# First projection chunk of a two-layer trunk, fed k tile by k tile with both token blocks in one instruction

## What was changed

The transposed x is laid out by k tile, both token blocks side by side, so that one ACT and one DVE instruction of 256 elements do what two of 128 did. The first weight tile comes as two transfers of 256 columns, and its matmuls are 256 columns wide. Tiles 2 and 3 of the first unit are separate transfers and separate splits. For each k tile PE does high by high, low by high and high by low, each for both blocks. Six small matmuls on zeros run at the start where eight did.

```diff
-WARM_UP = 8
+WARM_UP = 6
+            def x_at(k):
+                return PRE_N + k * SEQ
@@ sync
             turned(0)
             turned(1)
             turned(2)
-            sp.dma_start(piece(raw, 0, 1), weights(0, 0)[:, FIRST_TILES:HALF, :]).then_inc(raw_landed[0].sem, 16)
+            first_tile(2, tile_landed[2])
+            first_tile(3, raw_landed[0].sem)
             turned(3)
@@ tensor, opening
+                    for c in range(2):
+                        part = slice(c * SPLIT, (c + 1) * SPLIT)
+                        pe.wait_ge(corner_hi[c], 1)
+                        pe.wait_ge(turned_hi, 1)
+                        for b in range(BLOCKS):
+                            step(h_hi, w_hi, b, [0], part=part)
+                        pe.wait_ge(turned_lo, 1)
+                        for b in range(BLOCKS):
+                            step(h_lo, w_hi, b, [0], part=part)
+                        pe.wait_ge(corner_lo, c + 1)
+                        for b in range(BLOCKS):
+                            step(h_hi, w_lo, b, [0], part=part)
+                    for k in range(1, SINGLE):
+                        pe.wait_ge(turned_hi, k + 1)
...
+                        for b in range(BLOCKS):
+                            step(h_hi, w_hi, b, [k])
+                        pe.wait_ge(turned_lo, k + 1)
+                        for b in range(BLOCKS):
+                            step(h_lo, w_hi, b, [k])
...
+                        for b in range(BLOCKS):
+                            mm = step(h_hi, w_lo, b, [k])
@@ scalar
-            def turned_tile(b, k):
-                return act.activation(h_hi[:, k, b * P:(b + 1) * P], xt[:, x_at(b, k):x_at(b, k) + P], ACT.Copy, scale=pre[:, 0, k:k + 1])
+            def turned(k):
+                act.activation(h_hi[:, k, :], xt[:, x_at(k):x_at(k + 1)], ACT.Copy, scale=pre[:, 0, k:k + 1]).then_inc(turned_hi, 1)
...
-            act.dma_start(tile(raw, 0), weights(0, 0)[:, 0:1, :]).then_inc(tile_landed[0], 16)
+            for c in range(2):
+                act.dma_start(corner(raw, c), w_in[0, 0:P, c * SPLIT:(c + 1) * SPLIT]).then_inc(corner_landed[c], 16)
@@ vector
+            def low_turned(k):
+                dve.wait_ge(turned_hi, k + 1)
+                dve.scalar_tensor_tensor(out=h_lo[:, k, :], in0=xt[:, x_at(k):x_at(k + 1)], scalar=pre[:, 0, k:k + 1],
+                                         in1=h_hi[:, k, :].bitcast(F32), op0=ALU.mult, op1=ALU.subtract).then_inc(turned_lo, 1)
...
+            dve.wait_ge(corner_landed[0], 16)
+            dve.tensor_copy(corner(w_hi, 0), corner(raw, 0)).then_inc(corner_hi[0], 1)
+            low_turned(0)
+            low(lambda ring: corner(ring, 0), corner_hi[0], 1, corner_lo)
+            low(lambda ring: corner(ring, 1), corner_hi[1], 1, corner_lo)
```

More of the change, by code:

```diff
@@ L33 @@
 FIRST_TILES = 2
+SINGLE = 4
 SPLIT = WIDTH // 2
@@ L186, in build_trunk @@
         lo_done = count("lo_done", UNITS)
-        tile_landed = [sem(f"tile_landed{k}") for k in range(FIRST_TILES)]
-        tile_hi = [sem(f"tile_hi{k}") for k in range(FIRST_TILES)]
-        tile_lo = sem("tile_lo")
+        corner_landed = [sem(f"corner_landed{c}") for c in range(2)]
+        corner_hi = [sem(f"corner_hi{c}") for c in range(2)]
+        corner_lo = sem("corner_lo")
+        tile_landed = {k: sem(f"tile_landed{k}") for k in range(1, SINGLE - 1)}
+        tile_hi, tile_lo = sem("tile_hi"), sem("tile_lo")
         piece_landed, piece_hi, piece_lo = sem("piece_landed"), sem("piece_hi"), sem("piece_lo")
@@ L273, in build_trunk, with corner @@
         pos_i, frq = xt[:, DEPTH * KT + DEPTH:FREQ_AT].bitcast(I32), xt[:, FREQ_AT:PRE_N]
-        def x_at(b, k):
-            return PRE_N + ((k // FIRST_TILES * BLOCKS + b) * FIRST_TILES + k % FIRST_TILES) * P
+        def x_at(k):
+            return PRE_N + k * SEQ
         def tile(ring, k):
             return ring[:, 0, k:k + 1, :]
+        def corner(ring, c):
+            return ring[:, 0, 0, c * SPLIT:(c + 1) * SPLIT]
         def piece(ring, u, i):
@@ L291, in _, with first_tile @@
         def _(sp):
-            cuts = [0, x_at(1, 0)] + [x_at(0, FIRST_TILES * q) for q in range(1, 4)] + [XT_N]
+            cuts = [0, x_at(1)] + [x_at(FIRST_TILES * q) for q in range(1, 4)] + [XT_N]
             def turned(i):
                 sp.dma_start(xt[:, cuts[i]:cuts[i + 1]], x_t[:, cuts[i]:cuts[i + 1]]).then_inc(xt_landed[i], 16)
+            def first_tile(k, landed):
+                sp.dma_start(tile(raw, k), weights(0, 0)[:, k:k + 1, :]).then_inc(landed, 16)
             turned(0)
@@ L402, in opening, with step @@
                 def opening():
-                    def step(x, w, b, ks, stop=False):
+                    def step(x, w, b, ks, stop=False, part=slice(0, WIDTH)):
                         for k in ks:
-                            mm = pe.matmul(A[b][:, :], x[:, k, b * P:(b + 1) * P], w[:, k // HALF, k % HALF, :],
-                                           start=x is h_hi and w is w_hi and k == 0, stop=stop and k == KT - 1)
-                        return mm
-                    for k in range(FIRST_TILES):
-                        pe.wait_ge(turned_hi, k + 1)
-                        pe.wait_ge(tile_hi[k], 1)
-                        step(h_hi, w_hi, 0, [k])
-                        pe.wait_ge(turned_lo, k + 1)
[L415 to L426, removed]
+                            mm = pe.matmul(A[b][:, part], x[:, k, b * P:(b + 1) * P], w[:, k // HALF, k % HALF, part],
+                                           start=x is h_hi and w is w_hi and k == 0 and part.start == 0, stop=stop and k == KT - 1)
@@ new lines, in opening @@
+                    for k in range(1, SINGLE):
+                        pe.wait_ge(turned_hi, k + 1)
+                        if k < SINGLE - 1:
+                            pe.wait_ge(tile_hi, k)
+                        else:
+                            pe.wait_ge(hi_done.sem, 1)
+                        for b in range(BLOCKS):
+                            step(h_hi, w_hi, b, [k])
+                        pe.wait_ge(turned_lo, k + 1)
+                        for b in range(BLOCKS):
+                            step(h_lo, w_hi, b, [k])
+                        if k < SINGLE - 1:
+                            pe.wait_ge(tile_lo, k)
+                        else:
+                            pe.wait_ge(lo_done.sem, 1)
+                        for b in range(BLOCKS):
+                            mm = step(h_hi, w_lo, b, [k])
@@ L427, in opening @@
+                    mm.then_inc(first_half_used.sem, 1)
+                    for q in range(2, KT // FIRST_TILES):
+                        ks = range(FIRST_TILES * q, FIRST_TILES * (q + 1))
+                        pe.wait_ge(turned_hi, FIRST_TILES * (q + 1))
                         if q == 2:
@@ L429, in opening @@
                         else:
[L430 to L435, removed]
+                            pe.wait_ge(hi_done.sem, 2)
+                        for b in range(BLOCKS):
+                            step(h_hi, w_hi, b, ks)
+                        pe.wait_ge(turned_lo, FIRST_TILES * (q + 1))
+                        for b in range(BLOCKS):
+                            step(h_lo, w_hi, b, ks)
                         if q == 2:
@@ L438, in opening @@
                         else:
[L439 to L447, removed]
+                            pe.wait_ge(lo_done.sem, 2)
+                        for b in range(BLOCKS):
+                            mm = step(h_hi, w_lo, b, ks, stop=True)
+                            if q == 3:
+                                mm.then_inc(proj_done.sem, 1)
                 def first(g):
@@ L686, in square_x, with high @@
                                accum_out=ms_x[:, b:b + 1]).then_inc(x_squared.sem, 1)
-            def turned_tile(b, k):
-                return act.activation(h_hi[:, k, b * P:(b + 1) * P], xt[:, x_at(b, k):x_at(b, k) + P], ACT.Copy, scale=pre[:, 0, k:k + 1])
[L691 to L697, removed]
+            def turned(k):
+                act.activation(h_hi[:, k, :], xt[:, x_at(k):x_at(k + 1)], ACT.Copy, scale=pre[:, 0, k:k + 1]).then_inc(turned_hi, 1)
+            def high(part, landed, done):
+                act.wait_ge(landed, 16)
+                act.activation(part(w_hi), part(raw), ACT.Copy).then_inc(done, 1)
             def body(layer):
@@ L854, in _ @@
             act.wait_ge(xt_landed[0], 16)
-            turned(0, 0)
+            turned(0)
+            high(lambda ring: corner(ring, 1), corner_landed[1], corner_hi[1])
             act.wait_ge(xt_landed[1], 16)
-            turned(1, 0)
-            act.wait_ge(tile_landed[1], 16)
-            act.activation(tile(w_hi, 1), tile(raw, 1), ACT.Copy).then_inc(tile_hi[1], 1)
+            turned(1)
+            high(lambda ring: tile(ring, 1), tile_landed[1], tile_hi)
             act.wait_ge(xt_landed[2], 16)
[L861 to L864, removed]
+            turned(2)
```

(28 more changed lines are left out.)

## What the kernel has to compute

```python
def hybrid_layer(x, ...):
    h = rms_norm(x, pre_w, NORM_EPS)
    proj = jnp.einsum('bsd,dn->bsn', h, w_in)      # 1024 x 4680
    dq, dk, dv, dg, sq, sk, sv, sg, iq, ik, iw = jnp.split(proj, SPLIT_OFFSETS, axis=-1)
    ...                                             # two attention mixers, gates
    mix = jnp.concatenate([oa, ob], axis=-1)
    y = jnp.einsum('bsm,md->bsd', mix, w_out)      # 1024 x 1024
    return x + rms_norm(y, post_w, NORM_EPS)
```

## Where the time went without the edit

| what | value |
|---|---|
| median of 3 runs | 309.38 us (308.79 to 309.59) |
| the profiled execution's own time | 308.92 us |
| its span in the profile | 307.1 us |
| PE busy | 299.3 us, 97% |
| DVE busy | 237.9 us, 77% |
| ACT busy | 165.6 us, 54% |
| DMA, mean over the span | 168 GB/s |

### Profiler output for the unedited kernel

One profiled execution on the slowest core, in us unless ns is written; L12 is line 12 of the kernel. 1 busy time (PEld: TensorE's weight loads), 2 busy tenths in 40 slices (PEclk: granted clock), 3 DMA queues, 4 the chain that ended last, 5 costly groups with the idle time before them and its releaser, 6 DMA issues.

```text
span 307.1 us, 4467 instructions
## 1 busy us (share of the span) xinstructions
PE 299.3 (97%) x1628; PEld 252.5 (82%) x1628; DVE 237.9 (77%) x487; ACT 165.6 (54%) x290; POOL 67.1 (22%) x108
## 2 busy tenths in 40 slices
PE   7999999999999999999999999999999999999992
PEld 6799887888787888888888988778778788888892
DVE  4853899899899986874975777879999999688333
ACT  5985855545857374503665855473557627560101
POOL 5556000305123211001040820011503040110001
PEclk9999999999999999999999999999999999999998
DMA  7999959444413487220069894813460435200011
GB/s 247 371 373 386 375 175 385 152 135 142 137 20 120 139 302 244 75 66 18 1 185 339 282 343 164 288 44 131 153 206 36 140 130 185 95 2 0 2 68 68
DMA packets 27429, 51.62 MB, mean 168 GB/s; under 512 B 1040, under 2 KB 5648, under 8 KB 27408
## 3 DMA queue, kind: packets, MB, share of 16 engines
q1 hardware_dynamic: 27120, 50.82, 48.4%
q10 hardware_dynamic: 288, 0.52, 0.5%
HBM read 50.29 MB, written 1.05 MB: 167 GB/s over the span
## 4 chain that ended last, share of the span: by engine, by line
PE 95%; DMA 2%; ACT 0%; SPq 0%; DVE 0%; POOLq 0%; issue 0%; DVEq 0%; POOL 0%; ACTq 0%
PE bank_a L389 20%; PE bank_a L398 19%; PE bank_a L394 19%; PE bank_a L535 7%; PE bank_s L535 6%; PE bank_t L368 6%; PE bank_o L512 3%; PE bank_a L406 3%; DMA w_raw<-in_w_in 2%; PE bank_s L495 2%; PE bank_s L487 1%; PE bank_s L475 1%; PE bank_t L535 1%; PE bank_o L394 1%; PE bank_s L394 1%; PE bank_o L398 1%
## 5 line engine op out<-in xcount | busy, mean ns | idle before, releaser
L890 DVE TENSOR_TENSOR w_lo<-w_raw,w_hi 128x2048 fp32r<-128x2048 f32 (+1 forms) x46 | 98.8, 2157 | 19.8 <-ACT w_hi L669 19.6
L669 ACT ACTIVATE w_hi<-w_raw 128x2048 fp32r<-128x2048 f32 (+1 forms) x46 | 82.0, 1787 | 39.1 <-PE bank_a L398 30.8
L389 PE MATMUL bank_a<-w_hi,h_hi 128*128 128x512 f32 (+1 forms) x272 | 73.2, 390 | 0.0
L398 PE MATMUL bank_a<-w_lo,h_hi 128*128 128x512 f32 (+1 forms) x272 | 70.2, 380 | 0.0
L394 PE MATMUL bank_a<-w_hi,h_lo 128*128 128x512 f32 (+1 forms) x272 | 70.0, 379 | 0.0
L394 PEld LDWEIGHTS bank_a<-w_hi,h_lo 128*128 128x128 f32 x272 | 49.8, 188 | 9.8
L398 PEld LDWEIGHTS bank_a<-w_lo,h_hi 128*128 128x128 f32 x272 | 49.5, 188 | 10.1 <-DVE w_lo L890 0.7
L389 PEld LDWEIGHTS bank_a<-w_hi,h_hi 128*128 128x128 f32 x272 | 47.4, 188 | 10.0 <-issue 2.7
L1313 POOL TENSOR_TENSOR rt<-nat,tab 128x256 f32<-128x256 f32 x10 | 7.4, 739 | 109.7 <-ACT nat L716 109.6
L732 ACT ACTIVATE xt_pbuf<-xt_pbuf,st 128x128 f32<-128x128 f32 (+1 forms) x48 | 21.4, 446 | 12.7 <-DVE st L1017 12.4
L716 ACT ACTIVATE nat<-bank_a,st 128x512 f32<-128x512 f32 x20 | 13.6, 685 | 21.5 <-PE bank_a L398 21.3
(11 more groups left out here) (194 smaller groups left out, 444.0 us busy)
## 6 DMA issues: line engine op xcount, KB each, us to landing
w_raw<-in_w_in SPq DMA_DIRECT2D x30, 1024.0 KB, 5.3
w_raw<-in_w_out SPq DMA_DIRECT2D x8, 1024.0 KB, 5.0
w_raw<-in_w_in SPq DMA_DIRECT2D x8, 584.0 KB, 7.0
w_raw<-in_w_in SPq DMA_DIRECT2D x3, 512.0 KB, 6.6
prm<-in_rows SPq DMA_DIRECT2D x2, 705.0 KB, 6.2
xres<-in_x SPq DMA_DIRECT2D x2, 512.0 KB, 9.7
xt_pbuf<-in_x_t SPq DMA_DIRECT2D x3, 256.0 KB, 5.8
out<-xres SPq DMA_DIRECT2D x3, 256.0 KB, 2.1
```

Source lines behind the costliest of these rows:

```text
L389: pe.matmul(bank, h_hi[:, HALF * half + kk, tok], whi[:, kk, :], start=half == 0 and kk == 0, stop=False)
L398: mm = pe.matmul(bank, h_hi[:, HALF * half + kk, tok], wlo[:, kk, :], start=False, stop=half == 1 and kk == HALF - 1)
L669: act.activation(unit(w_hi, u), unit(raw, u), ACT.Copy).then_inc(hi_done.sem, 1)
L890: dve.tensor_tensor(unit(w_lo, u), unit(raw, u), unit(w_hi, u).bitcast(F32), ALU.subtract).then_inc(lo_done.sem, 1)
```

## On the chip

Change in run time: +0.24%.

The changed kernel takes 309.75 us (median of 20 runs, 308.85 to 311.61) against 309.20 us (20 runs, 308.79 to 310.13). The ratio is 1.0024, with a 95% interval of 1.0013 to 1.0034: 0.24% slower, where 309.3 us and "within 0.3%" were forecast. (The two medians alone are 0.18% apart; the longest runs weigh in the ratio.) Five of its 20 runs took 311.09 to 311.61 us and the others 308.85 to 310.03 us; the kernel before has no such second group. Each kernel has one traced run, and times inside the kernel are read from that one.

The account below looks back on a forecast made before the run. The prediction took a later weight unit's transfer, with DMA engines full from 20 to 28 us, as the bound: -0.9 us in the opening, +0.9 at that unit, perhaps -0.1 from order, giving 309.3 us, range 308.5 to 309.9 us.

Parts of the forecast that it names:

- within 0.3%: Whole kernel: time changes by no more than 0.3% either way, chance 0.76.
- the sum: Whole kernel: -0.9 us in the opening, +0.9 at the later weight unit, perhaps -0.1 from order, giving 309.3 us.
- TensorE starts near 4.6 us, some 0.75 us sooner.: Opening: first matmuls need only half a weight tile and one x instruction, so start near 4.6 us against 5.35 us.
- The second idle stretch shrinks by perhaps 0.3 us.: Opening: TensorE's 0.46 us of idle time before 8.89 us shrinks by perhaps 0.3 us.
- slower: Full DMA stream: half tiles' shorter rows and extra issues delay it some 0.3 us, 309.7 us; over 0.3% slower, chance 0.09.
- The opening ends 0.9 us earlier.: End of the opening: about 0.9 us earlier, from the sooner start and smaller idle stretch, less a little for 256-column matmuls.
- An earlier opening does not reach the end, as a weight unit further on hangs on its transfer.: Behind the opening: TensorE 0.9 us early stands about 1.0 us at that unit; both kernels go on from 31.7 us.
- the unit foreseen: Next full-width weight unit: reaches ACT at 27.42 us after a 2.37 us wait, low part done at 31.66 us.
- 0.19 us of idle time of the weight load: Weight load at 31.72 us: had stood 0.19 us for the unit's low part, would stand about 1.0 us.

Follow-up runs that it names:

- the one of 312.94 us: Changed kernel with the first weight tile in two halves by partition (64 rows of 2 KB), not by column: 311.39 us (4 runs, 311.12 to 312.94), ratio 1.0085.
- the one of 312.1 us: Traced run of the whole-first-tile kernel with tile 1 issued only after the first small matmul: 310.05 us (10 runs) against 309.06 us, ratio 1.0037.
- a third kernel with a late tile 1: Changed kernel with tiles 2 and 3 as one 512 KB transfer on SyncE's queue again: 311.45 us (7 runs), ratio 1.0058; traced run 309.46 us.

## Review

### Why the prediction was wrong in its direction

The main cause of the slowdown is the transfer of weight tile 1, the second 128x512 tile of the first chunk, which comes too late. Splitting the first tile (tile 0) into two transfers gives ACT's queue one more issue, so that tile 1 is issued at 1.70 us and no longer at 1.56 us. That puts it behind SyncE's third transfer, issued at 1.63 us, and it reaches ACT at 7.42 us, not 5.87 us. TensorE idles 1.15 us before the matmuls of tile 1, and the opening ends at 17.82 us, not 17.14 us. With the first tile as one transfer and all else of the change in place, tile 1 is issued at 1.56 us again and the time is that of the kernel before (309.14 us against 309.28 us, ratio 1.0001); with that same kernel, but tile 1 issued at 1.87 us, it lands at 7.57 us and the kernel takes 310.05 us against 309.06 us (1.0037).

309.3 us were forecast, a trace below the 309.38 us known then, and 309.75 us came out against 309.20 us. That this is inside the range of 308.5 to 309.9 us is luck: the forecast was a gain of 0.9 us that is held back further on, and what happened was a loss that the sum did not contain. Point by point:

- "TensorE starts near 4.6 us, some 0.75 us sooner." Right, and more: 4.17 us, 1.18 us sooner. The halves account for 0.38 us of it: with the whole first tile it starts at 4.55 us.
- "The second idle stretch shrinks by perhaps 0.3 us." This is the step that failed. It took the landing of tile 1 as fixed, priced only TensorE, ACT and DVE, and put no cost on one more issue on ACT's queue ahead of it; the extra issues stood only under "slower", as a delay of the full stream. Tile 1 came 1.55 us later, and the stretch grew from 0.46 us to 1.15 us.
- "The opening ends 0.9 us earlier." Wrong for the change, by the step above: it ends 0.68 us later. With the whole first tile it ends at 16.23 us, 0.91 us earlier, so without the late tile the rest of the change gives what was forecast.
- "An earlier opening does not reach the end, as a weight unit further on hangs on its transfer." Borne out for the most part, by one trace. In the kernel with the whole first tile TensorE is 0.91 us early behind the opening. It is 0.49 us ahead after a wait for the low part of an earlier unit, which was not in the sum, and 0.27 us ahead after the wait for the unit foreseen; the medians show 0.14 us, inside the noise. Leaving 0.91 us of matmuls out of the opening of the kernel before gave 0.35 us (ratio 0.9993, 0.9984 to 1.0002), but in its trace a late transfer had used up the head start, so it does not say how complete the hold is.
- The same argument hid the risk. The waits behind the opening swallow a TensorE that comes early; they give nothing to one that comes late. The prediction read 0.19 us of idle time of the weight load as TensorE standing at that unit, but the matmuls had followed one another without a gap there. After the change they start at 32.47 us against 31.80 us, 0.67 us later, nearly all of the 0.68 us of the opening, and the spans of the traced runs differ by 0.5 us (307.6 us against 307.1 us). The reason the prediction gave for "slower" (a full DMA stream delayed by 0.3 us further on) is not what happened: the unit lands at 27.27 us against 27.42 us.
- Five of the changed kernel's 20 runs took 311.1 to 311.6 us. The prediction had no term for it. In two other kernels with a late tile 1 such long runs were traced, and in both TensorE runs at half pace for some us behind its waits. It comes about in two ways. In the one of 312.94 us the granted clock falls from 1.00 to 0.50 at 7.68 us and is back at 14.51 us. In the one of 312.1 us it had not yet risen: matmuls are at half pace before the wait and after it (512 columns in 0.43 us), and the first clock record, to 1.00, stands at 13.46 us. With the idle stretch of the changed kernel filled by five small matmuls, none of 11 runs stood above 310.3 us (by chance 4 times in 100), and the ratio was 1.0017 (1.0007 to 1.0027). So the long runs very likely come from the idle time that the late tile leaves. Which of the two ways it is in the five runs is not shown; their granted clock over the whole run, 0.993 or 0.994, is hardly below that of other runs (0.994 to 0.999), where the run with the fall has 0.984. Nor does idle time always do it: in a third kernel with a late tile 1 TensorE idled 2.07 us and then ran at full pace. The late tile itself is half of the 0.24% or more: the 15 other runs average 309.60 us against 309.23 us, 0.12%. The Trainium skill, "TensorE: Matmul & The Clock Gate", section "What's actually happening", says that a clock gate passes either half or all of the pulses, by how busy the engine has lately been; the levels of these traces agree, 0.50 and 1.00 in the clock records and 0.43 and 0.23 us for 512 columns.

Left open: why an issue 0.14 us later costs 1.55 us. By the order of issue, tile 1 stands behind 256 KB more than before, the x of SyncE's third transfer. Busy time of the changed kernel from 3 to 6 us (PE, PEld, DVE, ACT, POOL, PEclk, DMA share, GB/s):

```profile
3.00:6.00 3.00, 2.79 (x13) 2.53 (x13) 1.85 (x5) 1.46 (x4) 1.98 (x6) 1.00 0.96 320
```

At these 320 GB/s I estimate 0.8 us for 256 KB, half of what was lost. The landing records of the traces, 16 parts for each transfer, show where the rest is: in a few late parts. Before, 15 parts of tile 1 are there by 5.24 us and the last at 5.85 us. In the changed kernel 11 parts are there by 5.66 us and the other five between 6.03 and 7.40 us. With tile 1 issued at 1.87 us, 15 are there by 6.30 us and the last at 7.54 us. Tile 2, which SyncE issues at 2.10 us, is complete only at 7.86 us in the changed kernel, so no later transfer as a whole has overtaken tile 1. Such late parts are not special to tile 1: in the kernel before with four matmuls less, tile 1 is complete at 5.00 us, and the x behind it has 15 parts by 5.91 us and the last at 6.88 us. What holds them up is not shown. The Trainium skill, "DMA: Bandwidth & Descriptors", section "Issuing engines are not separate DMA queues", says that what ScalarE and SyncE issue runs on the same DMA engines and interleaves; the traces agree in that tile 1, on ACT's queue, is there at 5.87 us or at 7.42 us according to its order against a transfer of SyncE's.

### What to carry to other kernels

When a first transfer is split in two, look at what is queued behind it: the extra issue (some 0.45 us here) moves the transfers behind it, here by 0.14 us, and one that slips behind another queue's large transfer can lose far more than the shift, here 1.55 us. Price the change by the landing of the next operand, not only of the first. And a wait further on is one-sided: here it took most of a gain (0.27 us left of 0.91 us) and passed a loss on almost whole (0.67 us of 0.68 us), so "no change" is then near the best case and not the middle.

### What the runs showed that was not expected

- Issue of tile 1 at 1.56 us against 1.70 to 2.02 us, around SyncE's issue at 1.63 us: there by 5.09 to 5.87 us against 7.36 to 8.25 us.
- The first tile as two transfers of 64 partitions is there at 5.70 us, where the two column halves of 128 partitions, in the changed kernel, are there by 4.28 us, with the same bytes.
- In the trace at 312.1 us the profile prints a granted clock of 1.00 where 512-column matmuls start 0.43 us apart, the pace of 1.2 GHz; its first clock record stands only at 13.46 us. In the trace at 312.94 us the records show 0.50 for the same pace. Ahead of the first record only the spacing of the matmuls tells the clock.
- A late landing can be a few parts of one transfer: 11 of 16 parts of tile 1 by 5.66 us, the last at 7.40 us.
